# A chunked two-mixer scan: another order on every engine's queue, states decayed on GpSimd, inverse blocks copied by ScalarE

**Trace summary.** How to read it: one execution, slowest core, us unless ns; L and a number is a source line. 1 busy time by engine, 2 the same in 40 slices (tenths; PEclk the granted TensorE clock), 3 DMA queues, 4 the chain that set the end, 5 groups by cost and what they waited for, 6 DMA issues and landing times.

```text
span 1421.4 us, 22136 instructions
## 1 busy us (share of the span) xinstructions
PE 1391.8 (98%) x8579; PEld 1158.5 (82%) x8579; DVE 992.8 (70%) x1501; ACT 633.1 (45%) x1148; POOL 161.5 (11%) x178
## 2 busy tenths in 40 slices
PE   9999999999997998999999999999999999999998
PEld 8877888888877887888888888888888888888886
DVE  7594544462127876368988999999999675577567
ACT  6343455422213444258663443343445444454455
POOL 3000001210004332010000000000000245400000
PEclk9999999999997999999999999999999999999999
DMA  8642334546723332645342344334327766424223
GB/s 255 90 74 30 45 82 117 151 112 109 165 75 98 121 121 91 208 139 187 118 126 82 119 129 139 117 104 151 117 89 256 241 193 195 139 82 133 90 60 147
DMA packets 153256, 181.16 MB, mean 127 GB/s; under 512 B 21241, under 2 KB 92095, under 8 KB 153152
## 3 DMA queue, kind: packets, MB, share of 16 engines
q1 hardware_dynamic: 153152, 179.74, 43.4%
HBM read 130.43 MB, written 49.28 MB: 126 GB/s over the span
## 4 chain that ended last, share of the span: by engine, by line
PE 90%; DVE 5%; issue 2%; ACT 2%; DMA 1%; DVEq 0%; SPq 0%; ACTq 0%
PE psum L2491 9%; PE psum L2492 9%; PE psum L2493 9%; PE psum L2432 5%; PE psum L2431 5%; PE psum L2430 5%; PE psum L2405 4%; PE psum L2404 4%; PE psum L2403 4%; PE psum L688 4%; PE psum L690 4%; PE psum L689 4%; PE psum L747 3%; PE psum L746 3%; PE psum L748 3%
## 5 line engine op out<-in xcount | busy, mean ns | idle before, releaser
L165 DVE TENSOR_TENSOR w_wlo<-w_raw,w_whi 128x1024 fp32r<-128x1024 f32 x66 | 88.0, 1335 | 240.7 <-ACT w_whi L150 240.6
L150 ACT ACTIVATE w_whi<-w_raw 128x1024 fp32r<-128x1024 f32 x66 | 69.8, 1060 | 182.4 <-PE psum L2405 80.3
L3224 DVE TENSOR_TENSOR g_slot<-w_raw,g_slot 128x512 fp32r<-128x512 f32 x77 | 69.1, 898 | 57.5 <-ACT g_slot L2798 57.5
L688 PE MATMUL psum<-h_hi,w_whi 128*128 128x512 f32 x256 | 100.7, 393 | 0.0
L690 PE MATMUL psum<-h_hi,w_wlo 128*128 128x512 f32 x256 | 99.7, 390 | 0.0
L689 PE MATMUL psum<-h_lo,w_whi 128*128 128x512 f32 x256 | 99.7, 389 | 0.0
L2798 ACT ACTIVATE g_slot<-w_raw 128x512 fp32r<-128x512 f32 x77 | 48.8, 634 | 104.6 <-PE psum L2432 99.4
L2403 PE MATMUL psum<-w_whi,m_hi 128*128 128x512 f32 x224 | 87.8, 392 | 0.0
L2405 PE MATMUL psum<-w_whi,m_lo 128*128 128x512 f32 x224 | 87.2, 389 | 0.0
L2404 PE MATMUL psum<-w_wlo,m_hi 128*128 128x512 f32 x224 | 87.2, 389 | 0.0
L2491 PE MATMUL psum<-m_hi,w_whi 128*128 128x512 f32 x212 | 82.8, 391 | 0.5 <-DVE w_wlo L2046 0.5
(11 more groups left out here) (439 smaller groups left out, 3731.2 us busy)
## 6 DMA issues: line engine op xcount, KB each, us to landing
w_raw<-in_w_up SPq DMA_DIRECT2D x39, 512.0 KB, 4.0
w_raw<-in_w_in SPq DMA_DIRECT2D x36, 512.0 KB, 6.6
s_rows<-pair_work SPq DMA_DIRECT2D x11, 1024.0 KB, 4.2
w_raw<-s_rows SPq DMA_DIRECT2D x44, 256.0 KB, 2.6
g_rows<-pair_work SPq DMA_DIRECT2D x18, 512.0 KB, 2.8
w_raw<-g_rows SPq DMA_DIRECT2D x33, 256.0 KB, 3.8
w_raw<-in_w_out SPq DMA_DIRECT2D x16, 512.0 KB, 4.7
mixed_home<-in_w_down SPq DMA_DIRECT2D x32, 256.0 KB, 4.0
```

The source lines that it names most:

```text
L688: pe.matmul(out, wh[:, w], self.hi[:, kt, part], start=(kt == 0), stop=False)
```

**Old kernel.**

| | before |
|---|---|
| median of three runs | 1422.48 us (1422.22 to 1425.53) |
| the profiled execution's own time | 1423.17 us |
| its span in the trace | 1421.4 us |
| TensorE matmul busy | 1391.8 us (98%) |
| TensorE weight load busy | 1158.5 us (82%) |
| VectorE busy | 992.8 us (70%) |
| ScalarE busy | 633.1 us (45%) |
| GpSimd busy | 161.5 us (11%) |
| the chain that ended last | TensorE 90%, VectorE 5%, issue 2%, ScalarE 2%, DMA 1% |

**Reference program.**

```python
def hgrn2_chunked(q, k, v, log_f):
    """S_t = diag(f_t) S_{t-1} + k_t v_t^T (k_t = 1 - f_t), o_t = S_t^T q_t."""
...
def gated_delta_chunked(q, k, v, log_a, beta):
    """S_t = a_t (I - beta_t k_t k_t^T) S_{t-1} + beta_t k_t v_t^T, o_t = S_t^T q_t."""
...
def hybrid_mixer(h, w_in, ...):
...
    o_a = hgrn2_chunked(to_heads(jax.nn.silu(hq)), to_heads(1.0 - f),
                        to_heads(hi), to_heads(jnp.log(f)))
    o_a = from_heads(rms_norm(o_a, hgrn_out_norm)) * jax.nn.silu(hg.astype(jnp.float32))
...
    o_b = gated_delta_chunked(gq, gk, to_heads(gv), log_a.transpose(0, 2, 1),
                              beta.transpose(0, 2, 1))
    o_b = from_heads(rms_norm(o_b, gdn_out_norm)) * jax.nn.silu(gz.astype(jnp.float32))
    mixed = jnp.concatenate([o_a, o_b], axis=-1).astype(h.dtype)
    return mixed @ w_out
...
    x = x + rms_norm(mix, mix_norm_post[i])
    h = rms_norm(x, ffn_norm_pre[i])
    x = x + rms_norm(conv_gated_mlp(h, w_up[i], ffn_conv[i], w_down[i]), ffn_norm_post[i])
    ple = (p[i] @ w_ple[i]) * jax.nn.sigmoid(x @ w_ple_gate[i])
    x = x + rms_norm(ple, ple_norm_post[i])
```

**Change tried.** All queues of the scan are put in another order, and some PSUM products move to other banks. In TensorE's loop, the levels of chunk c + 1 now stand between those of chunk c + 2 throughout; the first chunk's levels run before the loop, among the first of the second chunk. GpSimd multiplies each of the two states by its decay into a tile of its own (`pool_keep`, `pool_hkeep`), after which VectorE's state update is one operation over all heads instead of four. The masked copies of `dt32` and `dt64` into the inverse (`dve_dt`) become plain block copies on ScalarE (`act_dt`). At level 7, the score products of odd heads go to other PSUM partitions, and are placed by two ScalarE copies instead of one. The queue of SyncE's loads is reordered alike.

```diff
-    SCORE_BANK = (2, 0, 7, 6, 0, 6, 2, 5)
-    BANK_OF = {"oh": 5, "dt64": 1, "turn": 3, "solve": 7, "hd": 1, "y32": 3, "gd": 6, "og": 4, "dt32": 0, "dx": 3, "mix_h": 1, "y64": 2, "mix_g": 7, "ks": 3}
+    SCORE_BANK = (2, 1, 7, 3, 6, 7, 6, 5)
+    BANK_OF = {"oh": 5, "dt64": 7, "turn": 2, "solve": 0, "hd": 1, "y32": 3, "gd": 0, "og": 4, "dt32": 3, "dx": 2, "mix_h": 6, "y64": 6, "mix_g": 1, "ks": 0}
...
+            self.kept, self.hkept = t("g_kept"), t("h_kept")
...
-                ins = pe.matmul(self.packed(out)[keys, h, queries].rearrange("p (n m) -> p n m", m=m), kk[:, h, keys],
+                at = slice(h % 2 * m, h % 2 * m + m) if n == LEVELS else keys
+                ins = pe.matmul(self.packed(out)[at, h, queries].rearrange("p (n m) -> p n m", m=m), kk[:, h, keys],
                                 self.half(q[:, h, b * size:(b + 1) * size], m, 1), start=True, stop=True)
...
-        for n in range(1, LEVELS + 1):
-            self.banks.released(pe, ("score", c, n))
+        self.banks.released(pe, ("score", c, LEVELS - 2))
+        self.banks.released(pe, ("score", c, LEVELS))
...
+    def act_dt(self, act, c, level):
+
+        m, key, xt = (SB, 2 * SB)[level], (("dt32", "dt64")[level], c), heads(self.xt[c % 2][:])
+        self.done(act, key if level else ("dx", c))
+        out = heads(self.banks.of(key))
+        for at in range(0, P, 2 * m):
+            rows, cols = slice(at, at + m), slice(at + m, at + 2 * m)
+            ins = act.activation(xt[rows, :, cols], out[rows, :, cols], ACT.Copy)
+        self.banks.release(ins, key)
...
-            ins = act.activation(sc[keys, :, queries], out[keys, :, at // 2:at // 2 + m], ACT.Copy)
+            if n < LEVELS:
+                ins = act.activation(sc[keys, :, queries], out[keys, :, at // 2:at // 2 + m], ACT.Copy)
+        if n == LEVELS:
+            for side in range(2):
+                ins = act.activation(sc[keys, side::2, queries], out[side * m:(side + 1) * m, side::2, :], ACT.Copy)
         self.banks.release(ins, key)
...
     def dve_state(self, dve, c):
-        key, small = ("gd", c), self.front.small
+        key = ("gd", c)
         self.done(dve, ("og", c))
         if c:
-            self.banks.released(dve, ("gd", c - 1))
-        for h in range(NH):
-            here = self.hs(self.state, h)
-            ins = dve.scalar_tensor_tensor(out=here, in0=here, scalar=small[:, 4, c, h:h + 1],
-                                           in1=self.hs(self.banks.of(key), h), op0=ALU.mult, op1=ALU.subtract)
-        self.banks.release(ins, key)
+            dve.wait_ge(self.s["g_kept"], c)
+        self.banks.release(dve.tensor_tensor(self.state[:], self.kept[:], self.banks.of(key), ALU.subtract), key)
 
     def dve_hstate(self, dve, c):
         key = ("hd", c)
         self.done(dve, key)
         if c:
-            self.banks.released(dve, ("hd", c - 1))
-        for h in range(NH):
-            here = self.hs(self.hstate, h)
-            ins = dve.scalar_tensor_tensor(out=here, in0=here, scalar=self.k.spans[LEVELS][:, h, c:c + 1],
-                                           in1=self.hs(self.banks.of(key), h), op0=ALU.mult, op1=ALU.add)
-        self.banks.release(ins, key)
+            dve.wait_ge(self.s["h_kept"], c)
+        self.banks.release(dve.tensor_tensor(self.hstate[:], self.hkept[:], self.banks.of(key), ALU.add), key)
...
+    def pool_keep(self, pool, c):
+
+        self.banks.released(pool, ("gd", c))
+        decay = self.front.small[:, 4, c + 1, :].unsqueeze(2).broadcast_to([P, NH, P])
+        pool.tensor_tensor(heads(self.kept[:]), heads(self.state[:]), decay, ALU.mult).then_inc(self.s["g_kept"], 1)
+
+    def pool_hkeep(self, pool, c):
+
+        self.banks.released(pool, ("hd", c))
+        decay = self.k.spans[LEVELS][:, :, c + 1:c + 2].broadcast_to([P, NH, P])
+        pool.tensor_tensor(heads(self.hkept[:]), heads(self.hstate[:]), decay, ALU.mult).then_inc(self.s["h_kept"], 1)
+
```

More of the change, by code:

```diff
@@ L1254, in __init__ @@
             self.stat = t("stat", 4 * 2 * NH)
-        names = ("cleared", "emptied", "lt_in", "x_in", "xt_in", "at_in", "kd_in", "v_in", "h_gate_in", "g_gate_in", "rhs", "q_begun",
+        names = ("cleared", "emptied", "lt_in", "x_in", "xt_in", "at_in", "kd_in", "v_in", "h_gate_in", "g_gate_in", "rhs", "q_begun", "g_kept", "h_kept",
                  "squared", "rooted", "inverted", "mixed_hi")
@@ L1336, in sp @@
         self.sp_lt_x(sp, 1)
+        self.sp_gate(sp, 0, 0)
+        self.sp_at(sp, 1)
+        self.sp_gate(sp, 0, 1)
+        self.sp_kd(sp, 1)
         for c in range(NT + 1):
+            if c >= 2:
+                self.sp_v(sp, c - 1)
+            if c < NT - 2:
+                self.sp_lt_x(sp, c + 2)
+            if 0 < c < NT - 1:
+                self.sp_at(sp, c + 1)
+            if 0 < c < NT:
+                self.sp_gate(sp, c, 1)
             if c < NT - 2:
                 self.sp_xt(sp, c + 2)
-            if c < NT:
+            if 0 < c < NT:
                 self.sp_gate(sp, c, 0)
[L1342 to L1345, removed]
+            if 0 < c < NT - 1:
                 self.sp_kd(sp, c + 1)
-                self.sp_at(sp, c + 1)
-            if c < NT - 2:
-                self.sp_lt_x(sp, c + 2)
     def sp_gate(self, sp, c, g):
@@ L1543, in pe @@
         self.pe_score(pe, 0, 0)
+        self.pe_y32(pe, 1)
+        self.pe_score(pe, 0, 1)
+        self.pe_score(pe, 0, 2)
         self.pe_solve(pe, 0)
-        self.pe_score(pe, 0, 1)
+        self.pe_score(pe, 0, 3)
+        self.pe_score(pe, 1, 0)
+        self.pe_score(pe, 0, 4)
         self.pe_gd(pe, 0)
-        self.pe_score(pe, 0, 2)
+        self.pe_dt32(pe, 1)
+        self.pe_score(pe, 0, 5)
+        self.pe_score(pe, 1, 1)
         self.pe_og(pe, 0)
-        self.pe_y32(pe, 1)
-        self.pe_score(pe, 0, 3)
-        self.pe_dt32(pe, 1)
+        self.pe_score(pe, 0, 6)
         self.pe_dx(pe, 1)
+        self.pe_score(pe, 1, 2)
+        self.pe_score(pe, 0, 7)
         self.pe_y64(pe, 1)
+        self.pe_score(pe, 1, 3)
         for c in range(NT + 1):
[L1555 to L1577, removed]
             if 0 < c < NT:
                 self.pe_og(pe, c)
[L1580 to L1588, removed]
             if 0 < c < NT - 1:
                 self.pe_y64(pe, c + 1)
-            if c < NT - 1:
                 self.pe_score(pe, c + 1, 3)
@@ L1594, in pe @@
                 self.pe_mix(pe, c - 1, 1, self.BANK_OF["mix_g"])
+            if c < NT - 2:
+                self.pe_score(pe, c + 2, 0)
             if c < NT - 1:
                 self.pe_ks(pe, c + 1)
+                self.pe_score(pe, c + 1, 4)
+                self.pe_dt64(pe, c + 1)
+            if c < NT:
+                self.pe_oh(pe, c)
+            if c < NT - 2:
+                self.pe_y32(pe, c + 2)
+            if c < NT - 1:
+                self.pe_score(pe, c + 1, 5)
+            if c < NT - 2:
+                self.pe_score(pe, c + 2, 1)
+            if c < NT - 1:
+                self.pe_solve(pe, c + 1)
+                self.pe_score(pe, c + 1, 6)
+                self.pe_turn(pe, c)
+            if c < NT - 2:
+                self.pe_dt32(pe, c + 2)
+                self.pe_score(pe, c + 2, 2)
+                self.pe_gd(pe, c + 1)
+            if c < NT - 1:
+                self.pe_hd(pe, c)
+            if c < NT - 2:
+                self.pe_dx(pe, c + 2)
+            if c < NT - 1:
+                self.pe_mix(pe, c, 0, self.BANK_OF["mix_h"])
+                self.pe_score(pe, c + 1, 7)
     def act_inverse(self, act, c, level):
@@ L1667, in act @@
         self.front.finished(act)
[L1668 to L1671, removed]
         self.slabs.round(act, self.front.first["q"] + NH + 1, self.multiplied)
-        for c in range(NT + 1):
-            if 2 <= c < NT:
-                self.act_inverse(act, c, 1)
[L1676 to L1694, removed]
+        for c in range(NT + 2):
+            if 2 <= c <= NT:
+                self.act_dt(act, c - 1, 1)
+            if c >= 2:
+                self.act_squares(act, c - 2, 0)
+                self.act_root(act, c - 2)
+            if 0 < c < NT:
+                self.act_inverse(act, c, 0)
[7 more added lines that the diff above has]
+                self.act_mix(act, c - 2, 0)
+            if 0 < c < NT:
+                self.act_dt(act, c, 0)
+            if 0 < c <= NT:
+                self.act_place(act, c - 1, 7)
+            if 0 < c < NT:
+                self.act_inverse(act, c, 1)
+            if 0 < c <= NT:
+                self.act_squares(act, c - 1, 1)
+            if 2 <= c <= NT:
+                self.act_mix(act, c - 2, 1)
     def dve_dt(self, dve, c, level):
@@ L1816, in dve @@
         self.front.left(dve)
-        for sc in self.sc:
-            dve.memset(sc[:], 0.0)
-        for zero in (self.state, self.hstate):
+        self.front.finished(dve)
+        self.dve_rhs(dve, 0)
+        for zero in (*self.sc, self.kept, self.hkept):
             ins = dve.memset(zero[:], 0.0)
```

(49 more changed lines are left out.)

**Predicted.** TensorE was taken to set the scan's pace, leaving at most 1.36 us a chunk to win. From 1422.5 us, 6.2 us won and 0.5 us lost in filling gave 1416.8, say 1416.5 us, between 1410 and 1422.

**After the run.** Run time went up by 2.9%.

| | before | after |
|---|---|---|
| median | 1422.35 us (4 runs, 1420.89 to 1425.53) | 1462.38 us (4 runs, 1462.29 to 1468.27) |
| ratio, 95% interval | | 1.0293 [1.0279, 1.0307] |
| the profiled execution's own time | 1423.17 us | 1468.27 us, the longest of the four |
| its span | 1421.4 us | 1466.5 us |
| TensorE matmul busy | 1391.8 us | 1406.7 us |

The change is slower by 40.0 us. The view of TensorE's waits, from 415 to 620 us of the kernel after, shows one new wait that stands above all others, and no longer the two on which the forecast rested. L1540 is the first product of `oh`; the wait at L1414 is that of `y32`. The profiled execution was 5.9 us above the median, so its waits cannot be set against the 40.0 us to the microsecond. Columns: total us, times, longest us.

A forecast was written before the change was run, and what follows sets the result against it.

The forecast's parts named there:

- the two on which the forecast rested: TensorE's waits for VectorE each chunk: delta heads' output product 0.6 us (bank emptying), last inverse step 0.5 us (copy).
- At most 1.36 us a chunk can be won: Filled scan: a chunk takes 17.32 us, TensorE busy 15.96 at full clock, and the change removes no matrix work.
- Two waits of TensorE for VectorE would go, about 0.95 us a chunk: Scan chunks: new order shortens waits for bank emptying and inverse copy; 0.95 us over some 6.5 chunks, 6.2 us.
- VectorE is relieved, and both it and GpSimd have room: Scan chunk: two state updates save VectorE about 0.7 us, masked copies go to ScalarE; GpSimd rises from 6.9 to 9.5.
- The sum of these steps is the time: Whole kernel: 1422.5 - 6.2 + 0.5 = 1416.8, say 1416.5 us.
- Filling loses 0.5 us: Scan's filling stage: tiles cleared later on VectorE and a second chunk's product in GpSimd's queue cost 0.5 us.
- The way to be slower was a GpSimd product ahead of a key level: Scan: 1.28 us products delay TensorE's next score, 1.3 us on 7 chunks, 3 us half clock; about 1427; slower 0.09.

**Why the prediction was wrong.**

The forecast was 1416.5 us, faster by about 6; measured were 1462.38 us, slower by 40.0.

**The main cause of the measured outcome is the order of SyncE's loads.** In the changed kernel the rows of `v` for a chunk's HGRN2 output product (`oh`) are issued last in a burst of loads of 256 KB each (eight in each of the first five of these chunks), and the first of the eight waits for a product of the next chunk, `y64`, which TensorE reaches only shortly before `oh`. In one chunk the load was free to go at about 480 us, when its old rows had been read, was issued at 487.30 and landed 6.5 us later; TensorE stood still for 4.2 to 6.9 us in each of six chunks and 2.9 us in the last, 39.3 us in all. With this one load moved ahead of the wait and nothing else touched, the kernel took 1420.17 us: 42.2 us less, which is all of the 40.0 us lost and a little more, and no wait of `oh` is left. With the same load moved behind that wait in the old kernel, it took 1436.40 us, 14.9 us more than the old kernel measured beside it (1421.5 us), with six waits on this load of 15.1 us in all.

**The half clock is a consequence.** In each of these waits TensorE was idle, and the `oh` product behind it ran at a granted clock of 0.50, its matmuls at 421 ns where they took 275 ns once the wait was gone, so that the whole product took 3.7 us instead of 2.1. In `oh`, nothing of that stayed with the load moved.

**Step by step:**

- *At most 1.36 us a chunk can be won:* held but for 0.2 us. With the load of `v` moved and one more product moved in the filling stage, four full chunks took 15.76 to 16.62 us against 17.32; the shortest won 1.56 us, as TensorE's own busy time had fallen from 15.96 to 15.76 us.
- *Two waits of TensorE for VectorE would go, about 0.95 us a chunk:* held. Neither is to be found in the chunks of the changed kernel, nor with the load moved. With both moves the four chunks took 16.13 us on average, 1.19 us less than before, and the kernel 1414.48 us, 0.9956 of the time before [0.9941, 0.9972], so a small gain was there to be had.
- *VectorE is relieved, and both it and GpSimd have room:* the room held, the relief did not show: VectorE was busy 14.31 us in a chunk of the changed kernel, where it was 13.87, as its scaling of the queries became some 1.3 us a chunk longer. A wide state update took 0.69 us (0.75 was assumed), GpSimd's decays 1.2 us each (1.28 assumed), and GpSimd was busy about 8.8 us a chunk (9.5 assumed).
- *The sum of these steps is the time:* **this is the step that failed.** It counted TensorE, VectorE and GpSimd, and put SyncE's loads, whose order the change alters as well, at nothing without a reason. The term that was left out is 39.3 us of waits on the rows of `v`, and the half clock behind each.
- *Filling loses 0.5 us:* mis-sized. The second chunk's `y32` now stands second in TensorE's queue, ahead of level 1 of the first chunk, and waited 7.4 us for its loads; behind it TensorE ran at a granted clock of 0.50 from 425.5 to 447.2 us, where the kernel before had 0.59 from 426.4 to 444.7. The first output product of the scan began at 447.2 us, where it began at 444.7 before. With the load of `v` moved, moving this product back as well gave 5.7 us by the medians, and its wait fell from 7.5 to 2.6 us.
- *The way to be slower was a GpSimd product ahead of a key level:* no. TensorE has no wait on the scaled keys in the chunks of the changed kernel. The terms given for this case also add up to about 1428.5 us, not 1427; nothing rests on that.

What a trace of the old kernel could have told: `v` was issued 8.0 us ahead of its use. The new queue puts the wait for `y64` of the next chunk ahead of it, and in the new TensorE queue only five products stand between `y64` and `dt64`, the last one ahead of `oh`. Loads took 2.6 to 4.0 us to land already when fewer came together. So that there would be a wait could be read off the two queues: behind `y64` come seven issues of about 0.47 us, then the landing, against some 3.4 us of TensorE's work as the trace of the changed kernel has it. From this an estimate is 7 x 0.47 + 3.7 - 3.4 = 3.6 us a chunk with the old landing time (a median of 3.7 us); with the 6.5 us of the changed kernel, which could not be known ahead, it is 6.4 us, near the waits that were measured.

That a load's issue row is short tells nothing of its cost. The issue took 0.43 us and the data landed 6.5 us later. The Trainium skill, Perfetto Trace Analysis, section Per-instruction lifecycle, says that the movement of a DMA's data lies outside the window that the profiler reports; this trace agrees (0.43 against 6.5 us).

What stays open: with the load of `v` moved alone, 4.6 us of pauses on TensorE name no releaser, one of them within a single product, its half clock at the start of the scan lasted some 10 us longer than before, and its ten runs spread from 1414.58 to 1426.33 us. No run isolated these. Nor were the GpSimd decays and the ScalarE copies timed apart from the new order.

**What to carry to other kernels.**

SyncE's queue was worked off in order: each load waited for all that the loads ahead of it waited for, as the rows of `v`, free at about 480 us, were issued at 487.30. When queues are reordered, write down for each load the event that frees its buffer and the product that needs it, and order the queue by the first; a load with an early release and an early use must not stand behind one with a late release. If a wait is put down to "issue", look for a load whose issue time plus landing time is the time at which the wait ends.

**What the runs showed of the hardware that had not been expected.**

A load of 256 KB is no constant: the same rows took 3.7 us to land in the kernel before (median of five), 2.6 us when issued ahead of the burst (median of five), and 5.2 to 6.8 us as the last of eight (five loads).

VectorE's query scaling doubled beside GpSimd. Timeline of the kernel after: L1749 took 0.42 us with GpSimd idle, 0.87 us when a GpSimd product had begun 0.08 us before it, and two of them 2.17 us beside two GpSimd products.

```profile
482.93 0.42 DVE L1749 TENSOR_TENSOR hgrn_q<-hgrn_q,h_span 128x256 f32<-128x256 f32 x1
...
484.53 0.67 POOL L1900 TENSOR_TENSOR hgrn_k<-hgrn_k,h_span 128x256 f32<-128x256 f32 x1 [2.36 <-PE psum L1473]
484.61 0.87 DVE L1749 TENSOR_TENSOR hgrn_q<-hgrn_q,h_span 128x256 f32<-128x256 f32 x1
...
485.58 1.27 POOL L1892 TENSOR_TENSOR hgrn_q<-hgrn_q,hgrn_f 128x512 f32<-128x512 f32 x1 [0.38 <-PE psum L1458]
485.74 2.17 DVE L1749 TENSOR_TENSOR hgrn_q<-hgrn_q,h_span 128x256 f32<-128x256 f32 x2
...
486.94 0.69 POOL L1900 TENSOR_TENSOR hgrn_k<-hgrn_k,h_span 128x256 f32<-128x256 f32 x1
```

In each case VectorE's operation ended some 0.3 us after GpSimd's: 485.48 after 485.20, and 487.91 after 487.63. The Trainium skill, SBUF — State Buffer, section SBUF: two separate sides, says that a VectorE operation with two SBUF inputs and a GpSimd operation that reads SBUF take one port pair in turn, and that the later of the two blocks for the whole of the earlier; the trace agrees. It cost VectorE about 1.3 us a chunk, (31.2 - 21.8) / 7 by the busy time of these operations after and before, but no time of the kernel: with the load of `v` moved, the scaling was still at a median of 0.86 us, and the profile puts no wait of TensorE's chunks down to it.
